# Pairs of attention heads in a two-block layer: norm factors, block order, bank use and fill of the head steps rearranged

## The chip, the cores and the metric

The kernel runs on one core of a Trainium2 chip. TensorE (PE in the profile), VectorE (DVE), ScalarE (ACT), GpSimd (POOL) and the queue that loads weights (SP) each run a list of instructions of their own and wait for each other on semaphores. The metric is the device time of one execution in microseconds.

## The reference

A sequence of 256 tokens of width 1024, held as two tiles of 128 tokens, passes through two blocks, in 32-bit precision.

- First block: a norm and one wide projection (3792 columns) give queries, keys and values of two kinds of attention. The first kind ("dsa", 8 heads with one shared key and value) keeps for each query the 64 keys with the highest score of an indexer of 8 heads; the second ("fox", 8 heads) adds sums of log forget gates to the logits. Each is gated by a silu and projected; the two are mixed by sigmoids of a merge projection, projected and added with a norm. Then comes a gated embedding.
- Second block, first layer: a projection, a pooling mixer (trailing means over 2, 4, 8 and 16 tokens and a small product for each of 4 groups) on 768 columns, attention of 4 heads to a memory of 256 tokens ("mem0") on the other 256, an output projection and an MLP of width 4096.
- Second layer: the same with "moba" attention in place of the pooling, 12 heads. With 256 tokens there is one block of keys, so this is plain causal attention. Its queries and keys are normed for each head, scaled by a gain and rotated. "mem1" is the memory attention of this layer; its queries and keys are normed for each head too.

For the normed heads the logits are `rms_norm(q)*gain . rms_norm(k)*gain / 8`, and softmax follows. The norm of a query is one factor for each token and head.

## The kernel before

**Products.** A weight unit is 512 rows of 512 columns. The queue SP loads it to `raw` (`load`, L446 on); ScalarE rounds it to `w_hi` (`split`, L673) and VectorE makes the rest `w_lo` (L1052); TensorE then does 24 products of 512 columns with the rounded and rest parts of the activations (`product`, L1558, the matmul at L1570). Four units are held in a ring: the call `unit(u)` in ScalarE's and VectorE's lists splits unit u+3. Two units make a block of 512 output columns in two of the eight accumulation banks. `evac` then scales and copies it out, the first tile on ScalarE (L722), the second on VectorE (L1079); `banks_free` makes TensorE wait for that before it writes these banks again, `blocks_read` before it reads the columns.

**Head steps.** Heads are handled in pairs, in step n of a run: the first (`RUN1`, steps 0 to 11: four of the indexer, four fox, four dsa pairs), the second (`RUN2`, 12 and 13: mem0), the third (`RUN3`, 14 to 21: two mem1 and six moba pairs). Each run has two steps more in which the last pairs end. All five engines walk the same steps. In step n TensorE issues `logits(n)` (L1713, first and second tile of queries, with the mask at L1728), `values(n-2)` (L1763, L1764), `qk_parts(n+1)`, which transposes queries and keys of the next pair (L1681), the fill, `gate_part` (L1692, transposes of the gate), and `transposes(n-1)` of the probabilities (L1741, L1745). ScalarE does the exponentials (`exps`, L788), `out_hi`, the copies of q and k (`copy_qk`, L763 to L767), splits and evacuations of the fill, the gate's tanh (L810) and half of the copies of the transposed probabilities (L815). VectorE does the maxima (`maxima`, L1192), `gate_product`, the normalisation (`normalise`, L1203), `out_lo`, the selection rounds of the indexer, splits and evacuations, `gate_sum` (L1239) and the other half of the copies (`copy_pt`, L1245).

**Fill.** `fill_of(n)` names the units of other products that TensorE does in step n: in the first run the rest of the wide projection and the merge projection, at its end both units of the fox branch; in the third run the last three moba blocks (units in steps 14 to 17, two each in 14 and 15), and in its last step half of the output projection.

**Banks.** The transposed probabilities of the first keys go to bank 2 (`b_t`), those of the second keys (`second_keys`) to the bank that also takes the second tile's logits of every second pair (banks 5 and 6, `b_s1`). So `logits(n)` waits, ahead of its second tile, for VectorE's copy of pair n-2. Bank 3 (`b_io`) takes `qk_parts` and `gate_part`.

**Norms of heads.** VectorE sums squares for each head (`head_squares`, L1119, L1120). GpSimd makes the factor by a power (L578; L591 for a pair of heads), multiplies queries or keys by factor and gain (`memq_norm` L592 and L594, `mem_norm` L600 and L601) or rotates them (`norm_and_rotate`, L610 to L616), in the order memq1, q0, k0, q1, k1, q2, k2 in the last layer. `qk_parts` waits for `memq_made` and `memk_made`, or for `moba_made`.

**Order of moba columns.** `MOBA_BLOCKS` pairs the ten pieces of 256 columns (0 to 2 are q, 3 to 5 k, 6 to 8 v, 9 the memory's queries) to blocks; `SQUARES_AT` says in which steps the sums of squares of q1, k1, q2 and k2 are taken.

**Pooling.** Unit U_POOL+2, `qk_parts` of the first mem0 pair, U_POOL+3, logits, and then in turn `pooled` (L1915, L1916), the pairs, `mixed` (L1923) into banks 0 and 1 for both halves of the groups, and the output projection. `groups(G_TOK0...)` transposes the pooled columns (L1630).

Of the kernel before, what the change touches and what calls it, by code (L numbers as in the profile page):

```python
# [18 lines left out]
ALU = mybir.AluOpType  # L19
# [54 lines left out]
N_SMALL = 13  # L74
# [63 lines left out]
def fill_of(n):  # L138

    def unit_of(first, block, i):  # L140
        return (first + i, block + i // 2, i % 2)
# [4 lines left out]
    if n == RUN1[-1] + 2:  # L146
        return [(U_BR + c, B_BR + c, 2) for c in range(2)]
    if n in MOBA_FILL:
        return [unit_of(U_MOBA + 2, B_MOBA + 1, i) for i in MOBA_FILL[n]]
    if n == RUN3[-1] + 2:  # L150
        return [(U_OUT1, B_OUT1, 0)]
    return []
# [4 lines left out]
MOBA_FILL = {14: (0, 1), 15: (2, 3), 16: (4,), 17: (5,)}  # L157
# [19 lines left out]
NORMED = ["memk1", "memk0", "memq0", "memq1", "q0", "k0", "q1", "k1", "q2", "k2"]  # L177
# [3 lines left out]
GAIN_PRE, GAIN_MIX, GAIN_MEM, GAIN_MLP = 0, 8, 24, 40  # L181


def build(nc, a, out):
    with ExitStack() as ctx:
# [28 lines left out]
        gain_cols = sb("gain_cols", [P, 56])  # L214
        gain_bc = sb("gain_bc", [P, D])
        head_gain = sb("head_gain", [P, 6, HD])
# [20 lines left out]
        b_hid = bank[4:8]  # L237

# [23 lines left out]
        pre_rows, gain_rows = memkv[0:8, 0, 0, 0:P], memkv[0:48, 0, 0, P:2 * P]  # L262
# [112 lines left out]
        def second_keys(n):  # L375

            return b_s1[n % 2][:, 0:2 * width0(n)], slice(2 * S, 2 * S + 2 * width0(n))

        def unit_source(u):
# [29 lines left out]
            if U_OUT1 <= u < U_FF1:  # L409
                return cut(a["w_out_2"][1], (u - U_OUT1) % 2, (u - U_OUT1) // 2)  # L410
# [12 lines left out]
        def landed(u):  # L423

            before = [v for v in range(u + 1) if land_slot(v) == land_slot(u)]
            return len(before) + sum(U_MOBA0 <= v < U_OUT1 for v in before)
# [19 lines left out]
        def _(sp):  # L446
            def load(u, slot, src, n):
# [4 lines left out]
                if len(src.shape) == 3:  # L452
# [41 lines left out]
        def _(gp):  # L494
# [10 lines left out]
                     (head_gain[:, 2:4, :], a["mem_q_gain_2"].partition_broadcast(P)),  # L505
                     (head_gain[:, 4:6, :], a["mem_k_gain_2"].partition_broadcast(P)),
# [74 lines left out]
            def memq_norm(what, gain):  # L581
# [3 lines left out]
                mean, r, power = (a_.rearrange("p (t n) -> p t n", t=NT) for a_ in  # L585
                                  (hstat[:, i, 0, :], hstat[:, i, 1, :], half[:]))
                v = normed_heads(what)
                for pr in range(2):
                    hs = slice(2 * pr, 2 * pr + 2)
                    link(gp.tensor_scalar(r[:, :, hs], mean[:, :, hs], 1.0 / HD, EPS, ALU.mult, ALU.add))  # L590
                    link(gp.tensor_tensor(r[:, :, hs], r[:, :, hs], power[:, :, hs], ALU.pow))  # L591
                    link(gp.tensor_tensor(v[:, :, hs], v[:, :, hs],  # L592
                                          r[:, :, hs].unsqueeze(3).to_broadcast([P, NT, 2, HD]), ALU.mult))
                    gp.tensor_tensor(v[:, :, hs], v[:, :, hs],  # L594
                                     gain.unsqueeze(1).unsqueeze(1).to_broadcast([P, NT, 2, HD]), ALU.mult)\
                      .then_inc(memq_made, 1)

            def mem_norm(what, gain, done):
                v = normed_heads(what)
                link(gp.tensor_tensor(v, v, head_factor(what), ALU.mult))  # L600
                gp.tensor_tensor(v, v, gain.unsqueeze(1).unsqueeze(1).to_broadcast([P, NT, 4, HD]), ALU.mult)\  # L601
                  .then_inc(done, 1)

            def norm_and_rotate(what):
# [5 lines left out]
                link(gp.tensor_tensor(scaled, v, head_factor(what), ALU.mult))  # L610
                gp.tensor_tensor(v, scaled, cos, ALU.mult).then_inc(*link.step())  # L611
                link(gp.tensor_tensor(by_sin, scaled, sin, ALU.mult))  # L612
# [8 lines left out]
            mem_norm("memk1", head_gain[:, 5, :], memk_made)  # L621
# [10 lines left out]
            for g in range(4):  # L632
                gp.dma_start(w_group[:, g], a["w_pool_group_2"][0, g].rearrange("(c p) n -> p c n", p=GC))\
                    .then_inc(pool_landed, 16)
            gp.wait_ge(sq_done, 10)
            rstd(4, D, NT, EPS)
            mem_norm("memk0", head_gain[:, 4, :], memk_made)
            memq_norm("memq0", head_gain[:, 2, :])
# [19 lines left out]
            memq_norm("memq1", head_gain[:, 3, :])  # L658
            for what in ("q0", "k0", "q1", "k1", "q2", "k2"):
# [7 lines left out]
        def _(act):  # L667
# [85 lines left out]
            def fill(n):  # L753
                for u, k, half_ in fill_of(n):
                    unit(u)
                    if half_ and BLOCKS[k] != "brb":
# [3 lines left out]
            def copy_qk(n):  # L760

                act.wait_ge(qk_tr, n + 1)
                ins = act.activation(qT[:], b_io[:, 0:S], ACT.Copy)  # L763
# [14 lines left out]
            def exps(n):  # L778
# [26 lines left out]
            def gate_tanh(g):  # L805
# [4 lines left out]
                act.activation(gate_t[:], b_io[:, 0:S], ACT.Tanh, scale=0.5).then_inc(gate_th, 1)  # L810
# [6 lines left out]
            def step(run, n):  # L817
# [1196 lines left out]
```

## Time and profile before

| | |
|---|---|
| median of 3 runs | 878.25 us (876.28 to 879.14) |
| the profiled execution | 881.29 us, span 879.5 us |
| granted TensorE clock, mean | 0.986 |
| TensorE busy | 829.1 us, 94% |
| VectorE, ScalarE, GpSimd busy | 527.8, 422.2, 125.2 us |
| weights and inputs moved | 140.55 MB, 160 GB/s |

The profile is of one execution; the span runs from its first to its last instruction. Busy time of TensorE is modelled, products overlap there by some 0.16 us, and so the distance between starts says what one costs. The three runs lie at about 59 to 204, 313 to 353 and 570 to 696 us of the span; the two MLPs, at 375 to 555 and 695 to 876, have next to no idle time on TensorE. Where a wait is named "issue" or "POOLq" the trace names no instruction that ended it.

### The profile page before, as it was taken

The page shows a single profiled execution, that of the slowest core. Times are in us where ns is not written, and L with a number is a line of the kernel's source. Part 1 is how long each engine was busy: PE and PEld are TensorE (multiplying, and loading weights), DVE is VectorE, ACT ScalarE, POOL GpSimd, SP SyncE. Part 2 cuts the span into 40 slices and gives each one's busy share as a digit, 9 for nine tenths or more (in the row PEclk, how much of TensorE's full clock was granted, in tenths as well). Part 3 has the DMA queues.
Part 4 walks back from the last instruction along what each step waited for, and adds up shares of the span by engine and source line. Part 5 has one row for each costly group of instructions (what it writes and reads, how often), then busy time and mean ns, then how long its engine had stood idle before and what let it go on. Part 6 is the DMA issues. An engine that isn't in the chain of part 4 may idle for free. (4 is left out here: it accounts for less than half of the span.)

```text
span 879.5 us, 11676 instructions
## 1 busy us (share of the span) xinstructions
PE 829.1 (94%) x4506; PEld 705.6 (80%) x4506; DVE 527.8 (60%) x640; ACT 422.2 (48%) x619; POOL 125.2 (14%) x158
## 2 busy tenths in 40 slices
PE   6999989989999969999999999998868999999998
PEld 6988867768878756899999998876645899999996
DVE  5546878666686655655555555677765565555552
ACT  7345745553655444454444444553545544444440
POOL 2400200000021350030000000087730010000000
PEclk9999999999999979999999999999989999999999
DMA  8941452236646541446555555444211455556541
GB/s 319 307 144 38 143 192 96 97 132 215 224 143 232 187 151 42 130 159 195 190 189 191 191 191 190 141 147 161 80 48 48 144 192 192 191 191 191 191 143 48
DMA packets 76053, 140.55 MB, mean 160 GB/s; under 512 B 2728, under 2 KB 22384, under 8 KB 76016
## 3 DMA queue, kind: packets, MB, share of 16 engines
q1 hardware_dynamic: 73984, 134.03, 45.6%
q0 software_dynamic: 1872, 5.94, 2.1%
q8 instruction: 25, 0.41, 0.2%
q14 instruction: 12, 0.10, 0.0%
q10 hardware_dynamic: 160, 0.07, 0.0%
HBM read 138.99 MB, written 1.05 MB: 159 GB/s over the span
## 5 line engine op out<-in xcount | busy, mean ns | idle before, releaser
L1052 DVE TENSOR_TENSOR w_lo<-raw,w_hi 128x2048 fp32r<-128x2048 f32 (+2 forms) x69 | 156.3, 2270 | 71.3 <-ACT w_hi L673 71.2
L673 ACT ACTIVATE w_hi<-raw 128x2048 fp32r<-128x2048 f32 (+2 forms) x69 | 129.9, 1885 | 81.5 <-PE bank L1570 56.7
L1458 DVE TENSOR_TENSOR w_lo<-raw,w_hi 128x2048 fp32r<-128x2048 f32 x48 | 110.1, 2294 | 91.6 <-ACT w_hi L970 91.6
L1570 PE MATMUL bank<-w_hi,b_hi 128*128 128x512 f32 x376 | 148.6, 395 | 1.6 <-issue 1.6
L1570 PE MATMUL bank<-w_hi,a_hi 128*128 128x512 f32 (+2 forms) x376 | 147.0, 391 | 1.6 <-issue 1.2
L1570 PE MATMUL bank<-w_lo,b_hi 128*128 128x512 f32 x376 | 146.6, 390 | 0.0
L1570 PE MATMUL bank<-w_hi,b_lo 128*128 128x512 f32 x376 | 146.5, 390 | 0.0
L1876 PE MATMUL bank<-a_hi,w_hi 128*128 128x256 f32 x512 | 145.3, 284 | 1.1 <-ACT tok L948 1.1
L1876 PE MATMUL bank<-a_hi,w_lo 128*128 128x256 f32 x512 | 144.9, 283 | 0.0
L1876 PE MATMUL bank<-a_lo,w_hi 128*128 128x256 f32 x512 | 144.9, 283 | 0.0
L1570 PE MATMUL bank<-w_hi,a_lo 128*128 128x512 f32 (+2 forms) x376 | 143.1, 381 | 0.0
L1570 PE MATMUL bank<-w_lo,a_hi 128*128 128x512 f32 (+2 forms) x376 | 142.9, 380 | 0.0
L970 ACT ACTIVATE w_hi<-raw 128x2048 fp32r<-128x2048 f32 x48 | 92.2, 1922 | 98.5 <-PE bank L1570 64.7
L1876 PEld LDWEIGHTS bank<-a_hi,w_hi 128*128 128x128 f32 x512 | 98.2, 192 | 2.0 <-DVE w_lo L1052 1.5
L1876 PEld LDWEIGHTS bank<-a_lo,w_hi 128*128 128x128 f32 x512 | 98.2, 192 | 0.5
L1876 PEld LDWEIGHTS bank<-a_hi,w_lo 128*128 128x128 f32 x512 | 98.2, 192 | 0.0
L1570 PEld LDWEIGHTS bank<-w_hi,b_hi 128*128 128x128 f32 x376 | 70.7, 188 | 16.3 <-issue 1.9
L1570 PEld LDWEIGHTS bank<-w_hi,b_lo 128*128 128x128 f32 x376 | 70.6, 188 | 14.9
L1570 PEld LDWEIGHTS bank<-w_lo,b_hi 128*128 128x128 f32 x376 | 70.7, 188 | 13.7
L1570 PEld LDWEIGHTS bank<-w_hi,a_hi 128*128 128x128 f32 x376 | 71.6, 191 | 12.3 <-issue 2.2
L1570 PEld LDWEIGHTS bank<-w_hi,a_lo 128*128 128x128 f32 x376 | 71.4, 190 | 11.7
L1570 PEld LDWEIGHTS bank<-w_lo,a_hi 128*128 128x128 f32 x376 | 71.6, 190 | 10.1
(238 smaller groups left out, 913.5 us busy)
## 6 DMA issues: line engine op xcount, KB each, us to landing
raw<-in_w_ff SPq DMA_DIRECT2D x64, 1024.0 KB, 5.1
raw<-in_w_out SPq DMA_DIRECT2D x12, 1024.0 KB, 5.1
raw<-in_w_in_moba SPq DMA_DIRECT2D x20, 512.0 KB, 4.7
raw<-in_w_merge SPq DMA_DIRECT2D x8, 1024.0 KB, 5.3
raw<-in_w_in SPq DMA_DIRECT2D x6, 880.0 KB, 7.4
m<-in_w_in SPq DMA_DIRECT2D x6, 880.0 KB, 8.8
raw<-in_w_mem_kv SPq DMA_DIRECT2D x4, 1024.0 KB, 5.3
raw<-in_w_ple_gate SPq DMA_DIRECT2D x4, 1024.0 KB, 5.1
```

What stands on the lines that cost most here:

```text
L673: act.activation(w_hi[:, slot, 0:n], landing[land][:, 0:n], ACT.Copy).then_inc(hi_ready, 1)
L970: act.activation(w_hi[:, (base + c) % RING, :], raw[:, (base + c) % RAW, :], ACT.Copy)\
L1052: dve.tensor_tensor(w_lo[:, v % RING, 0:n], landing[land_slot(v)][:, 0:n], w_hi[:, v % RING, 0:n].bitcast(F32), ALU.subtract).then_inc(lo_ ...
L1458: dve.tensor_tensor(w_lo[:, (base + c) % RING, :], raw[:, (base + c) % RAW, :], w_hi[:, (base + c) % RING, :].bitcast(F32), ALU.subtract). ...
L1570: ins = pe.matmul(banks[t][:, 0:n], xa[:, k0 + k, ts], wa[:, slot, w], start=first and k == 0 and q == 0, stop=last and k == kts - 1 and q ...
L1876: ins = pe.matmul(b_hid[f][:, 0:S], wa[:, slot, w], xa[:, 4 * half_ + k, :], start=half_ + k + q == 0, stop=half_ == 1 and k == 3 and q == 2)
```

## The change

- `second_keys` is now bank 3 for every pair. `logits(n)` no longer waits for a copy; `qk_parts(n)` waits for VectorE's copy of pair n-3, and `transposes(n)` for the copy of q and k of pair n+2. The gate's transposes go to bank 2, ahead of the fill; `transposes` waits for `gate_sum`, which VectorE now does ahead of the selection and the fill.
- In a step TensorE issues `qk_parts(n+1)` ahead of `values(n-2)`. ScalarE does `copy_qk(n+1)` ahead of the relus or exponentials, the tanh next, then `out_hi`.
- The queries of mem and moba heads are not multiplied by their norm factor. The factor times 1/8 is the scale of the exponential and of the maximum's negative (`query_factor`). For the memory heads the product of both gains scales the copy of the transposed queries, one column of `gain_cols`; moba's gains stay in the rotation tables. GpSimd's order in the last layer is q0, k0, memq1, q1, k1, q2, k2, and memk0 is normed ahead of the pooling's row norm.
- `MOBA_BLOCKS` is regrouped, `SQUARES_AT` with it. The first unit of the third moba block runs before step 14, with `qk_parts(14)` in its middle; units follow one a step, the last in halves; a unit of the output projection follows in quarters in steps 20 to 23. That projection takes its rows in the order of `OUT1_KTILES`, so that pairs that end late come late, and its units are loaded by two DMAs each.
- At the end of the first run each of the two extra steps has one unit of the fox branch with `values` in its middle; the dsa branch waits for the last pairs inside its products.
- Pooling: `qk_parts(first)` in the middle of U_POOL+2, logits inside U_POOL+3, pairs and `pooled` in a new order, the second half of `mixed` in banks 4 and 6, the first transposes of pooled columns after all mixing.

The diff, cut to its core:

```diff
+BR_FILL = {12: 0, 13: 1}
+MOBA_FILL = {14: (1,), 15: (2,), 16: (3,), 17: (4,), 18: (5, range(0, 2)), 19: (5, range(2, 4))}
+OUT_FILL = {20: 0, 21: 1, 22: 2, 23: 3}
-SQUARES_AT = {15: (("q1", B_MOBA + 1), ("k1", B_MOBA + 1)), 16: (("q2", B_MOBA + 2),), 18: (("k2", B_MOBA + 3),)}
-MOBA_BLOCKS = [(0, 9), (3, 6), (1, 4), (2, 7), (5, 8)]
+SQUARES_AT = {15: (("k1", B_MOBA + 1), ("q2", B_MOBA + 1)), 17: (("k2", B_MOBA + 2),)}
+MOBA_BLOCKS = [(0, 3), (1, 9), (2, 4), (5, 6), (7, 8)]
...
         def second_keys(n):
-            return b_s1[n % 2][:, 0:2 * width0(n)], slice(2 * S, 2 * S + 2 * width0(n))
+            return b_io[:, 0:2 * width0(n)], slice(2 * S, 2 * S + 2 * width0(n))
+        def query_factor(n, t):
+            kind, j = HEADS[2 * (n - N_IDX)]
+            i = NORMED.index(f"memq{kind[3]}" if kind[:3] == "mem" else f"q{j // 4}")
+            return hstat[:, i, 1, 4 * t + j % 4:4 * t + j % 4 + 2]
...
+            def query_power(what):
+                i = NORMED.index(what)
+                gp.wait_ge(head_sum, i + 1)
+                r = hstat[:, i, 1, :]
+                link(gp.tensor_scalar(r, hstat[:, i, 0, :], HD * EPS, None, ALU.add))
+                return gp.tensor_tensor(r, r, half[:], ALU.pow)
...
-            memq_norm("memq1", head_gain[:, 3, :])
-            for what in ("q0", "k0", "q1", "k1", "q2", "k2"):
+            norm_and_rotate("q0")
+            norm_and_rotate("k0")
+            query_power("memq1").then_inc(memq_made, 1)
+            for what in ("q1", "k1", "q2", "k2"):
                 norm_and_rotate(what)
...
-                        ins = act.activation(prob_of(n, t)[:, h, :], logits_of(n, t)[:, h, :], ACT.Exp, scale=SCALE,
+                        factor = SCALE if pr < N_GATES else query_factor(n, t)[:, h:h + 1]
+                        ins = act.activation(prob_of(n, t)[:, h, :], logits_of(n, t)[:, h, :], ACT.Exp, scale=factor,
...
             def step(run, n):  # ScalarE
+                if n + 1 in run:
+                    copy_qk(n + 1)
                 if n in run:
                     relus(n) if n < N_IDX else exps(n)
-                if n - 2 in run and n - 2 >= N_IDX and n < run[-1] + 2:
-                    out_hi(n - 2)
-                if n + 1 in run:
-                    copy_qk(n + 1)
...
                     link(dve.tensor_reduce(mx[:, pr, t, :], logits_of(n, t), AX.X, ALU.max))
+                        if kind_of(n)[:3] == "mem":
+                            dve.wait_ge(memq_made, int(kind_of(n)[3]) + 1)
+                        ins = dve.scalar_tensor_tensor(nmx[:, pr, t, :], mx[:, pr, t, :], -1.0, query_factor(n, t),
+                                                       ALU.mult, ALU.mult)
...
             def qk_parts(n):
-                gates_before = min(max(n - 1 - N_IDX - 1, 0), N_GATES)
-                if gates_before:
-                    pe.wait_ge(gate_cp, gates_before)
+                if n - 3 >= N_IDX:
+                    pe.wait_ge(pt_cp_v, n - 3 - N_IDX + 1)
...
             def logits(n):
-                    elif n - 2 >= N_IDX:
-                        pe.wait_ge(pt_cp_v, n - 2 - N_IDX + 1)
...
             def transposes(n):
+                if pr < N_GATES:
+                    pe.wait_ge(gate_cp, pr + 1)
...
+                last = next(r[-1] for r in (RUN1, RUN2, RUN3) if n in r)
+                pe.wait_ge(qk_cp, min(n + 2, last) + 1)
...
             def step(run, n):  # TensorE
+                if n > run[-1]:
+                    (fill_,) = fill_of(n)
+                    if len(fill_[3]) == 4:
+                        one_fill(fill_, {2: lambda: values_and_gate(n)})
+                    else:
+                        one_fill(fill_)
+                        values_and_gate(n)
+                    if n - 1 in run:
+                        transposes(n - 1)
+                    return
+                logits(n)
                 if n + 1 in run:
                     qk_parts(n + 1)
+                if n - 2 in run:
+                    values_and_gate(n)
...
-            product(U_POOL + 2, (U_POOL + 2) % RING, a_hi, a_lo, 0, banks_of(B_POOL + 1), True, False)
-            blocks_read(B_POOL)
-            qk_parts(first)
+            product(U_POOL + 2, (U_POOL + 2) % RING, a_hi, a_lo, 0, banks_of(B_POOL + 1), True, False,
+                    mid={2: lambda: qk_parts(first)})
+            product(U_POOL + 3, (U_POOL + 3) % RING, a_hi, a_lo, 4, banks_of(B_POOL + 1), False, True,
+                    mid={0: both(lambda: logits(first), lambda: qk_parts(second)), 3: lambda: logits(second)})
...
-            dense(U_MOBA, B_MOBA, a_hi, a_lo, ((), first_parts(RUN3[0], B_POOL + 1)))
-            blocks_read(B_MOBA)
+            dense(U_MOBA, B_MOBA, a_hi, a_lo)
+            banks_free(B_MOBA + 1)
+            product(U_MOBA + 2, (U_MOBA + 2) % RING, a_hi, a_lo, 0, banks_of(B_MOBA + 1), True, False,
+                    mid={2: lambda: qk_parts(RUN3[0])})
```

## Rows read from the trace of the kernel before

**Rows 1.** The page, section 1: busy time of each engine.
```profile
PE 829.1 (94%) x4506; PEld 705.6 (80%) x4506; DVE 527.8 (60%) x640; ACT 422.2 (48%) x619; POOL 125.2 (14%) x158
```

**Rows 2.** Three windows: length, busy (instructions) of PE, PEld, DVE, ACT, POOL, clock, DMA.
```profile
59.00:204.00 145.00, 134.06 (x651) 107.40 (x650) 103.25 (x230) 77.26 (x153) 6.12 (x16) 1.00 0.37 126
...
313.00:353.00 40.00, 30.12 (x138) 22.75 (x138) 21.15 (x38) 14.56 (x34) 10.31 (x11) 0.87 0.28 100
...
570.00:696.00 126.00, 108.57 (x466) 80.05 (x465) 86.20 (x136) 61.82 (x134) 58.63 (x50) 0.95 0.32 106
```

**Rows 3.** PE's waits, 59 to 204: us, times, longest.
```profile
PE bank L1713 <- DVE probT L1245: 5.5, 4, 2.6
...
PE bank L1570 <- issue: 2.8, 2, 1.6
...
PE bank L1763 <- DVE probT L1245: 1.7, 1, 1.7
...
PE bank L1713 <- ACT proj L722: 0.8, 1, 0.8
```

**Rows 4.** PE's waits, 313 to 353.
```profile
PE bank L1681 <- POOL proj L594: 8.0, 1, 8.0
...
PE bank L1763 <- issue: 1.8, 1, 1.8
```

**Rows 5.** PE's waits, 570 to 696.
```profile
PE bank L1681 <- POOLq L619: 6.9, 2, 4.4
...
PE bank L1713 <- DVE probT L1245: 4.1, 4, 2.2
...
PE bank L1763 <- DVE probT L1245: 2.8, 1, 2.8
...
PE bank L1713 <- ACT k_own L767: 2.7, 2, 1.4
```

**Rows 6.** PE's timeline, a moba step: start, us, line, operation.
```profile
637.67 0.60 PE L1741 MATMUL bank<-ident,prob 128*128 128x128 f32 x4
...
638.32 0.60 PE L1713 MATMUL bank<-k_own,qT 128*128 128x256 f32 x2
...
639.24 1.12 PE L1713 MATMUL bank<-k_own,qT 128*128 128x512 f32 x2 [0.21 <-DVE probT L1245]
...
640.31 1.02 PE L1763 MATMUL bank<-probT,proj 128*128 128x512 f32 x2
...
642.04 0.49 PE L1741 MATMUL bank<-ident,tok 128*128 128x128 f32 x3
```

**Rows 7.** PE's timeline, after the stand of 313 to 321.
```profile
322.80 0.63 PE L1570 MATMUL bank<-w_lo,a_hi 128*128 128x512 f32 x1
...
327.23 0.40 PE L1570 MATMUL bank<-w_hi,a_hi 128*128 128x512 f32 x1
...
327.46 0.39 PE L1570 MATMUL bank<-w_lo,a_hi 128*128 128x512 f32 x1
```

**Rows 8.** Groups of DVE by shape, 570 to 696: busy us, mean ns.
```profile
L1052 DVE TENSOR_TENSOR w_lo<-raw,w_hi 128x2048 fp32r<-128x2048 f32 x13 | 31.2, 2396 | 11.9 <-ACT w_hi L673 11.9
...
L1192 DVE TENSOR_REDUCE mx<-bank 128x2 f32<-128x512 f32 x10 | 6.9, 686 | 5.3 <-PE bank L1728 5.3
...
L1119 DVE TENSOR_TENSOR m<-proj 128x512 f32<-128x512 f32 x7 | 5.3, 750 | 0.5
...
L1203 DVE TENSOR_SCALAR prob<-prob,prec 128x256 f32<-128x256 f32 x10 | 6.1, 656 | 0.0
```

**Rows 9.** ACT's timeline, end of the last merge block.
```profile
184.38 1.27 ACT L733 ACTIVATE m<-bank,stat 128x512 f32<-128x512 f32 x2 [2.37 <-PE bank L1570]
```

**Rows 10.** Groups of POOL by shape, 570 to 660.
```profile
L578 POOL TENSOR_TENSOR hstat<-hstat,half 128x8 f32<-128x8 f32 x6 | 10.2, 1698 | 0.5
...
L616 POOL TENSOR_TENSOR proj<-proj,m 128x256 f32<-128x256 f32 x6 | 6.5, 1089 | 0.0
...
L614 POOL TENSOR_TENSOR proj<-proj,m 128x256 f32<-128x256 f32 x6 | 4.4, 741 | 0.5
```

More of the change, by code:

```diff
@@ L73 @@
 N_UNITS = U_FF1 + 4 * FF
-N_SMALL = 13
+N_SMALL = 15
 N_EARLY = 2
@@ L138, in fill_of, with unit_of @@
 def fill_of(n):
-    def unit_of(first, block, i):
-        return (first + i, block + i // 2, i % 2)
+    def unit_of(first, block, i, ks=range(4)):
+        return (first + i, block + i // 2, i % 2, ks)
     if n in IN_FILL:
@@ L237, in build, with bank_mixed @@
         b_hid = bank[4:8]
+        def bank_mixed(q, t):
+            return (bank[t], bank[4 + 2 * t])[q]
         def group_bank(g):
@@ L425, in landed @@
             before = [v for v in range(u + 1) if land_slot(v) == land_slot(u)]
-            return len(before) + sum(U_MOBA0 <= v < U_OUT1 for v in before)
+            return len(before) + sum(U_MOBA0 <= v < U_FF1 for v in before)
         def unit_size(u):
@@ L1248, in step @@
                 done = n - 2 in run and n - 2 >= N_IDX
+                if n > run[-1]:
+                    for u, k, half_, ks in fill_of(n):
+                        if 0 in ks:
+                            unit(u)
                 if n in run:
                     add_scores(n) if n < N_IDX else maxima(n)
-                if done and n - 2 - N_IDX < N_GATES and n < run[-1] + 2:
+                if done and n - 2 - N_IDX < N_GATES:
                     gate_product(n - 2)
@@ L1254, in step @@
                     normalise(n)
-                if done and n < run[-1] + 2:
+                if done:
                     out_lo(n - 2)
-                for u, k, half_ in fill_of(n - 1):
+                if gate_at(n) is not None:
+                    gate_sum(gate_at(n))
+                for u, k, half_, ks in fill_of(n - 1):
                     if half_ and BLOCKS[k] == "merge":
@@ L1473, in mlp, with out_projection @@
                 unit(base + 4 * FF - 1)
-            def out_projection(u, k, gx, gain, filled=False):
-                if not filled:
-                    unit(u)
+            def out_projection(u, k, gx, gain):
+                unit(u)
                 unit(u + 1)
@@ L1510, in _ @@
             unit(U_POOL + 3)
+            maxima(first)
+            normalise(first)
+            maxima(second)
             block_done(U_POOL + 3)
             evac(B_POOL + 1)
-            maxima(first)
-            copy_d(0)
-            normalise(first)
-            maxima(second)
-            copy_d(1)
             normalise(second)
             copy_pt(first)
+            copy_d(0)
             out_lo(first)
+            copy_d(1)
             copy_pt(second)
@@ L1557, in _, with product @@
         def _(pe):
-            def product(u, slot, hi, lo, k0, banks, first, last, n=CB, kts=4, col=0, used=True, mid=()):
+            def product(u, slot, hi, lo, k0, banks, first, last, n=CB, kts=4, col=0, used=True, mid=(), ks=None):
                 pe.wait_ge(lo_ready, u + 1)
                 pitch = n if kts == 4 else D
-                for k in range(kts):
+                for k in ks or range(kts):
                     if k in mid:
@@ L1938, in _ @@
             pooled(0)
-            logits(second)
+            values(first)
             pooled(1)
-            transposes(first)
-            values(first)
             transposes(second)
```

255 lines of the change are left out of this document (130 added, 125 removed).

## The prediction

> **What bounds the kernel now.** I read the page's busy shares first. TensorE is busy 829 of 879.5 us [rows 1], so no change of order can be worth more than the 50 us in which it stands, plus what a low clock costs. Next came the windows. The three runs of head steps hold most of that: 10.9 us of idle in 59 to 204, 9.9 in 313 to 353, 17.4 in 570 to 696 (length less PE busy) [rows 2]. The granted clock is 1.00, 0.87 and 0.95 in them: after the long stands it falls to the lower of its two levels (1.2 GHz, against 2.4), where one product is busy 0.63 us, and 0.39 to 0.40 later [rows 7]. Products start 0.23 us apart at the full clock, so a unit of 24 takes 5.5 us. In 313 to 353 some eleven slow products and four transposes cost about 2.7 us; in 570 to 696, 5% below full clock on 126 us is 6.3 at most, and I count 5.
>
> Then the waits of TensorE in each stretch, which name who came last. First run: the second logits matmul waits for VectorE's copy of the transposed probabilities (5.5 us, 4 times), fills wait for a bank (2.8, twice), values for the copy (1.7), the first step for a block's rows (0.8) [rows 3]. Second run: one stand of 8.0 for GpSimd's query norm, one of 1.8 before the values [rows 4]. Third run: 6.9 for GpSimd's rotation, 4.1 and 2.8 for copies, 2.7 for copies of k [rows 5].
>
> **The change part by part.** The work of TensorE stays what it is: as many products, logits, transposes and values. So each part is worth the stand that it removes, less what is late next.
>
> *No logits bank waits for copies.* A moba step's small work runs from 637.67 to 642.04 [rows 6]: transposes, first logits, second logits (behind a wait of 0.21), values, query and key transposes. The second keys' transposes now land in the bank of q and k, so the copy is awaited one place later, by the next `qk_parts`, after the second logits: about 1.1 us more room. The gate's transposes and `gate_sum` go ahead of the fill, so the copy no longer stands behind tanh and gate sum on VectorE. In the first run three of the four waits (0.9, 1.0, 1.0) go; of the longest, 2.6, I let 0.7 go, because VectorE's two weight splits, 2.4 us each [rows 8], still stand before that copy. That is 3.6 us.
>
> *Drain steps.* The values' wait of 1.7 goes behind half a unit. In its place the first branch fill waits for ScalarE's tanh of the last merge block, 1.27 us [rows 9], of which transposes (0.65 [rows 6]) hide half: 0.7 comes back. The second branch fill shares its bank with the first and still waits for VectorE: of 1.6 I leave 1.4. With the end-of-run wait hidden, the drain gives 1.8 in all.
>
> *ScalarE copies q and k ahead of the relus and exponentials.* The copy must wait for transposes issued after the logits, so the relus of the last indexer step end some 1.6 us later, and with them scores, forget sums and the next maxima on VectorE, on whose block evacuation TensorE already stands 1.2 us in the first fox step (one of the two in [rows 3]). I cost this at 0.9 after the 0.8 of the first step, which now needs no block rows until later. First run: 3.6 + 1.8 - 0.9 = 4.5 us gained; ends 2 (the copies come later still) and 8.5 (10.9 less the 1.4 and 1.0 that remain).
>
> *Pooling.* The norm of the memory queries becomes one power on GpSimd (1.7 us [rows 10]) and is needed only by the maxima, so the stand of 8.0 goes. What is late next: `qk_parts(first)` now sits in the middle of unit U_POOL+2, which ran before the stand, and waits for the evacuation of the block before; its factor and VectorE's split (2.4 us [rows 8]) put that 1.8 us after the old start of the stand. So TensorE stands 4.6 us, 2.7 us of products earlier, and is 3 us ahead afterwards. Then VectorE orders it: two splits, first maxima (4 operations, 1.7 us [rows 8]), exponentials, normalise. The second logits share a bank with the first and wait 0.5; `pooled(0)` needs the last block evacuated behind the second exponentials, 1.7; the group of pooled columns is now transposed after the mixing, and the output product waits 1.4 for its split, which mixing used to cover. Against that the 1.8 before the values goes, and most of the 2.7 of low clock. Sum: 3 + 1.8 + 2.7 - 0.5 - 1.7 - 1.4 = 3.9, call it 4; ends 0 (the clock falls all the same, VectorE a split later) and 8.4 (no wait after the 4.6).
>
> *Regrouped moba blocks and fill in quarters.* GpSimd rotates q0 and k0 at once after the first block and does one power for memq1 instead of norm and gain; `qk_parts(16)` finds its rows made, and the 6.9 goes. Every step has a unit, half or quarter to fill, so the waits on copies and k (4.1 + 2.8 + 2.7) have cover, and the low clock goes with its cause: 17.4 + 5 = 22.4, and some 3 of restarts after waits, at most 25.5 in all.
> What is late next is VectorE. Step 15 holds two maxima (0.69 + 0.3 each with its scaling), about 1.1 of waiting for exponentials, a normalise of four at 0.3 to 0.66, two sums of squares of 1.4, a split of 2.4, a copy of 0.7 [rows 8]: about 10.5 us, where TensorE has 8.4 (unit 5.5, logits 1.6, transposes 0.9 and 0.4 [rows 6, 7]). Steps 14, 16 and 17 come to 7 to 9.5 against 7.6 to 10. Besides, `maxima(14)` now waits on VectorE for memq1's factor, queued on GpSimd behind q0 and k0 (6 and 7 operations at the mean there, 58.6 us for 50 or 1.17 [rows 2]: 7 and 8.2 us), and block evacuation, splits and copies are queued behind it; it comes near 591, where `logits(14)` ends near 589. Done by hand, step by step, the fill of step 15 waits 1.9 for its bank, `qk_parts(17)` 2.8 for the copy, the short steps 19 to 23 together 2, and the MLP 0.6 for its split, because the residual's transposes come later. That is 7.3 off 25.5: 18 us gained. Ends: 12 (each VectorE step 1.5 us longer in four steps) and 25.
>
> *At nothing.* Exp with a scale per row: its bias is per row already, and ScalarE has 62 of 126 us busy [rows 2]; at 0.1 us on 72 of them it stays cover. Two more small constant DMAs on POOL's queue (four for two) are awaited by work that begins tens of us later; two DMAs a unit for the output weights: the moba weights come so today. Ends of each 0 and 0.5.
>
> **Sum.** 4.5 + 4 + 18 = 26.5. The profiled execution took 881.3 us, of which the span is 879.5; it lies 3.0 above the median of 878.25. So 854.8 for such an execution, 851.8 on the scale of the median: 852.
>
> GpSimd's last addition takes 1.09 us in the mean where its twin of the same shape takes 0.74 [rows 10]: some of them meet something on VectorE. The Trainium skill, SBUF — State Buffer, section "SBUF: two separate sides", says that both engines share one pair of ports as an exclusive lock, and the loser waits for the whole instruction. By that rule the operation that meets a 2.4 us split is longer by most of it, and the trace agrees in size; it speaks against a change that packs the same GpSimd work closer to the splits, and the last rival is its working out.
>
> **The rivals.**
> 1. *VectorE is the bound of the third run.* For: its load above, and 86 of 126 us busy already [rows 2]; in 106 it would be 81%. Against: only steps 14 to 17 are loaded so. Gain there 8 instead of 18, pooling 2, first run 4.5: 864.
> 2. *Nearly all stands go.* For: four of the named waits are of 2.6 us or less, and fill is moved to them. Against: VectorE's order is strict, and each copy stands behind a split. 8 + 7 + 24 = 39: 839.
> 3. *It doesn't do what it says:* the copies hold `qk_parts` as they held the logits, and the stand for GpSimd moves to VectorE's maxima. For: both waits remain, one place on. Against: that place has 1.1 us, or a unit, before it. With 0 in the first run, 0 in pooling and no more than 2 in the third: 876.
> 4. *Slower: GpSimd, packed closer against VectorE, becomes the bound of the third run.* Its 41 operations from q0 to k2 (three q of 6, three k of 7, memq1 of 2) come to 48 us at that mean of 1.17. `qk_parts(20)` needs k2 some 63 us after q0 starts. With a further 1.1 us on each (nearly half of them meeting a whole split of 2.4) it is 93, and with 5 of waiting for k2's block 35 us late, against 26.5 gained: 878.25 + 8.5 = 887. It decides from about 0.9 us more each. Against: today's mean already holds what such meetings cost, 0.35 on an addition and nothing on its twin [rows 10].
>
> **How the numbers follow.** Forecast, 845 to 860: 0.58. Rival 1, 860 to 870: 0.17. Rival 2, 836 to 845: 0.13. Rival 3: 0.05, over half of it within 0.3% of before (0.3% is about what a measurement of this kernel tells from no change). Rival 4: 0.07. The range that holds 8 in 10 is 840 to 869, from the middle of rival 2 to the far end of rival 1. Faster by over 0.3%: 0.58 + 0.17 + 0.13 + 0.02 = 0.90; within: 0.03; slower: 0.07.
>
> **What would show it.** In the profile after: no wait of a logits matmul for probT, and those left under `qk_parts`; in the pooling no stand over 5 us, and that one before the first q transposes; in the third run no wait on POOL, short ones on VectorE in steps 15 and 16, and a clock near 1.00. The stretch from the end of the first moba block to the MLP is 125 us now and would be 107. The forecast is wrong if GpSimd still ends TensorE's waits, if VectorE's copies come over 2 us after their transposes in most steps of the third run, or if the first run is not shorter.

## The result and the profile after

The changed kernel takes 872.65 us in the median of 7 runs (869.45 to 873.48), the kernel before 879.14 beside it: a ratio of 0.9917, 95% interval 0.9896 to 0.9939. It is faster by 0.8%, some 7 us, and not by the 26.5 that were forecast; the range of 840 to 869 doesn't hold it. The profiled execution spans 870.8 us against 879.5.

TensorE's busy time on the page, answering [rows 1]:

```profile
PE 830.6 (95%) x4506; PEld 708.5 (81%) x4506; DVE 522.3 (60%) x641; ACT 423.8 (49%) x619; POOL 112.7 (13%) x143
```

Windows of the kernel after (length; busy time and instructions of PE, PEld, DVE, ACT, POOL; granted clock; DMA): three that answer to [rows 2], then three short ones behind stands in the third run.

```profile
61.00:202.00 141.00, 136.27 (x660) 110.39 (x659) 104.74 (x233) 77.29 (x153) 6.16 (x16) 0.99 0.38 128
309.00:348.00 39.00, 33.15 (x151) 25.18 (x152) 21.18 (x38) 15.38 (x34) 1.93 (x2) 0.91 0.29 99
564.00:687.00 123.00, 107.68 (x464) 79.72 (x463) 80.42 (x136) 64.37 (x134) 51.63 (x41) 0.94 0.35 113
597.00:603.00 6.00, 4.90 (x13) 3.92 (x14) 4.27 (x12) 4.10 (x9) 0.00 (x0) 0.55 0.50 175
638.00:645.00 7.00, 6.04 (x20) 4.45 (x21) 4.03 (x13) 3.75 (x13) 0.00 (x0) 0.76 0.47 150
656.00:662.00 6.00, 5.31 (x18) 3.71 (x19) 3.66 (x13) 2.89 (x11) 0.00 (x0) 0.72 0.55 175
```

The first run is nearly free of idle time now (141.0 less 136.3, against 10.9 before) [rows 2], but the third run still has 15 us of it, and its clock is 0.94 where it was 0.95. The lower clock follows three stands there (0.55, 0.76, 0.72).

What TensorE waited for in the kernel after (us in total, times, longest), first run, answering [rows 3]:

```profile
PE bank L1601 <- issue: 3.5, 4, 1.9
PE bank L1601 <- ACT m L751: 0.7, 1, 0.7
```

Pooling, answering [rows 4]:

```profile
PE bank L1713 <- DVE proj L1105: 4.3, 1, 4.3
PE bank L1962 <- ACT proj L740: 1.9, 1, 1.9
PE bank L1601 <- DVE b_lo L1086: 1.5, 1, 1.5
```

Third run, answering [rows 5]:

```profile
PE bank L1601 <- issue: 5.3, 1, 5.3
PE bank L1797 <- DVE probT L1274: 4.3, 2, 4.0
PE bank L1713 <- DVE probT L1274: 3.5, 1, 3.5
PE bank L1743 <- ACT prob L812: 1.4, 1, 1.4
PE bank L1923 <- DVE a_lo L1090: 0.5, 1, 0.5
```

No logits matmul waits for a copy any more, and none waits for GpSimd. In their place stand a fill (5.3), the transposes of queries and keys (L1713, 3.5) and values (L1797, 4.0).

To see where the time went, I took five marks on TensorE's timeline in every profile: the product behind the first 48, the first transposes after the first run, the first transposes ahead of the pooling, and the first product of each of the two MLPs. The lengths between marks (us; each from one profiled execution; what lies between and behind the stretches stays within 0.1, what lies ahead of them is told at the end). The seven runs of the changed kernel lie within 4.0 us, so medians that are 1 to 2 us apart say little:

| kernel | median, us | first run | pooling | first MLP and third run |
|---|---|---|---|---|
| before | 879.1 | 191.2 | 85.0 | 319.2 |
| after | 872.7 | 185.3 | 83.2 | 316.2 |
| after, once more | 872.1 | 185.4 | 80.7 | 318.1 |
| memq1's factor early | 869.4 | 185.3 | 84.6 | 314.7 |
| splits under the exponentials | 863.7 | 185.4 | 84.4 | 306.4 |
| both | 858.8 | 185.3 | 84.3 | 303.5 |
| no late rotation | 869.8 | 185.4 | 84.8 | 311.7 |
| exponentials first | 867.9 | 182.9 | 83.2 | 315.3 |
| evacuation before split | 871.0 | 185.3 | 80.5 | 317.6 |
| banks back | 881.5 | 189.8 | 81.2 | 322.8 |
| pooling order | 868.1 | 185.4 | 79.3 | 316.6 |
| all orders | 849.0 | 181.0 | 77.9 | 301.3 |
| all orders, squares spread | 849.5 | 181.0 | 80.3 | 301.6 |
| all orders, no late rotation | 846.4 | 181.1 | 80.2 | 297.1 |

So the first run gained 5.9 (forecast 4.5), the pooling 1.8 in one profile and 4.3 in the other (forecast 4), the third run 3.0 and 1.1, where 18 was forecast. The five kernels from "memq1's factor early" to "exponentials first" leave the pooling's instructions as they are and took 83.2 to 84.8 there, a gain of 0.2 to 1.8; so the 4.3 is the exception. The question is, above all, the third run.

GpSimd's timeline there shows the first cause (start, us, operation): q0's two operations of 128x512, k0 from its sums on, and at 587.02 the factor of memq1.

```profile
569.33 3.00 POOL L627 TENSOR_TENSOR m<-proj,m 128x512 f32<-128x512 f32 x1
572.42 3.23 POOL L628 TENSOR_TENSOR proj<-proj,m 128x512 f32<-128x512 f32 x1
...
577.81 0.20 POOL L598 TENSOR_SCALAR hstat<-hstat 128x8 f32<-128x8 f32 x1 [0.20 <-DVE hstat L1146]
...
582.45 1.27 POOL L623 TENSOR_TENSOR proj<-m 128x512 f32<-128x512 f32 x1
...
587.02 1.66 POOL L608 TENSOR_TENSOR hstat<-hstat,half 128x8 f32<-128x8 f32 x1
```

VectorE's timeline shows what that factor holds, and the second cause, in the short steps:

```profile
568.89 2.29 DVE L1078 TENSOR_TENSOR w_lo<-raw,w_hi 128x2048 fp32r<-128x2048 f32 x1 [0.43 <-ACT w_hi L691]
572.08 2.41 DVE L1078 TENSOR_TENSOR w_lo<-raw,w_hi 128x2048 fp32r<-128x2048 f32 x1 [0.90 <-ACT w_hi L691]
...
582.23 0.69 DVE L1214 TENSOR_REDUCE mx<-bank 128x2 f32<-128x512 f32 x1 [0.75 <-PE bank L1743]
588.79 0.17 DVE L1220 SCALAR_TENSOR_TENSOR nmx<-mx,hstat 128x2 f32<-128x2 f32 x1 [5.88 <-POOL hstat L608]
...
591.60 3.54 DVE L1232 TENSOR_SCALAR prob<-prob,prec 128x256 f32<-128x256 f32 x4
595.06 2.28 DVE L1078 TENSOR_TENSOR w_lo<-raw,w_hi 128x2048 fp32r<-128x2048 f32 x1
597.26 0.74 DVE L1105 TENSOR_SCALAR proj<-bank,stat 128x512 f32<-128x512 f32 x1
...
601.43 1.14 DVE L1232 TENSOR_SCALAR tok<-tok,prec 128x256 f32<-128x256 f32 x4
...
632.64 2.67 DVE L1232 TENSOR_SCALAR prob<-prob,prec 128x128 f32<-128x128 f32 x4
...
636.12 2.29 DVE L1078 TENSOR_TENSOR w_lo<-raw,w_hi 128x2048 fp32r<-128x2048 f32 x1
638.44 0.42 DVE L1274 COPY probT<-bank 128x256 f32<-128x256 f32 x1
...
653.69 2.29 DVE L1078 TENSOR_TENSOR w_lo<-raw,w_hi 128x2048 fp32r<-128x2048 f32 x1 [0.60 <-ACT w_hi L691]
656.02 0.42 DVE L1274 COPY probT<-bank 128x256 f32<-128x256 f32 x1
```

The first maximum is taken at 582.23, and its scaling waits 5.88 for memq1's factor. Everything of VectorE's step stands behind it: normalisation, split, and at 597.26 the evacuation for which the fill of step 15 waits till 598. Further down, the copies of transposed probabilities (L1274, at 638.44 and 656.02) each stand behind a split of 2.29 that nobody needs yet. TensorE's stands of 3.5 and 4.0 end with those two copies.

### The profile page after: what moved, and what is told of

It reads as the page before. It is cut to its first block, busy times and chain, and to the rows that moved or that the text cites. A ratio compares the mean times of both kernels' runs of the same rounds, so it can differ in the third digit from the quotient of the medians.

```text
span 870.8 us, 11685 instructions
## 1 busy us (share of the span) xinstructions
PE 830.6 (95%) x4506; PEld 708.5 (81%) x4506; DVE 522.3 (60%) x641; ACT 423.8 (49%) x619; POOL 112.7 (13%) x143
## 4 chain that ended last, share of the span: by engine, by line
PE 56%; ACT 3%; DVE 2%; issue 1%; POOL 1%; ACTq 0%; DVEq 0%; POOLq 0%
PE bank L1601 29%; PE bank L1923 21%; PE bank L1797 1%; ACT prob L812 1%; ACT w_hi L691 1%; DVE w_lo L1078 1%; PE bank L1661 1%; PE bank L1798 1%; PE bank L1615 1%; PE bank L1970 1%; PE bank L1743 1%; PE bank L1713 0%; PE bank L1962 0%; DVE prob L1232 0%; PE bank L1773 0%
## 5 line engine op out<-in xcount | busy, mean ns | idle before, releaser
L1601 PE MATMUL bank<-w_hi,a_hi 128*128 128x512 f32 (+2 forms) x376 | 149.9, 399 | 8.4 <-issue 7.9
L1601 PEld LDWEIGHTS bank<-w_hi,b_lo 128*128 128x128 f32 x376 | 70.7, 188 | 15.2
```

What stands on the lines that cost most here:

```text
L1601: ins = pe.matmul(banks[t][:, 0:n], xa[:, kt, ts], wa[:, slot, w], start=first and k == 0 and q == 0, stop=last and k == kts - 1 and q == 2)
```

## The experiments

My theory (A): the time is lost to order in the queues: memq1's factor behind k0 on GpSimd, and splits ahead of the copies on VectorE. Rival (B): VectorE's own load bounds these steps, with operations that GpSimd lengthens; the normalisation at 591.60 takes 3.54 for four where it takes 1.14 at 601.43.

**memq1's factor early.**

```diff
             norm_and_rotate("q0")
+            query_power("memq1").then_inc(memq_made, 1)
             norm_and_rotate("k0")
-            query_power("memq1").then_inc(memq_made, 1)
```

> GpSimd makes memq1's factor between q0 and k0 instead of behind both; nothing else changes against the changed kernel (872.7 us). Theory A (order in the queues): VectorE's wait of 5.9 us ahead of the first maxima of the third run shrinks to under 1, and with it go TensorE's stand of 1.4 before the logits of step 15, most of that of 5.3 before the fill of step 15 (up to 2.5 may stay, VectorE's load) and the 2.0 of low clock behind it: 6 us faster than the changed kernel, 865 to 868. Rival B (VectorE's own load, its operations lengthened by GpSimd's, sets these steps): the wait goes, but the normalisation and splits fill the time; at most 2 us faster, 870 to 873.

869.39 us, ratio to before 0.9873 (0.984 to 0.9905): 3 faster than the changed kernel, between the two theories. TensorE's waits in the third run of that kernel:

```profile
PE bank L1797 <- DVE probT L1274: 4.3, 2, 4.0
PE bank L1713 <- DVE probT L1274: 3.5, 1, 3.5
PE bank L1713 <- issue: 3.4, 1, 3.4
PE bank L1601 <- issue: 1.7, 1, 1.7
```

The 5.3 is 1.7 now and the 1.4 is gone, as A has it. But a wait of 3.4 appears at `qk_parts(17)` (L1713, from 600.5 to 604.0; the trace names no instruction, and VectorE's copy of step 15 ends at 603.9): the next late thing had been covered by the first. Those are the two waits that the prediction had put there, at 1.9 and 2.8: its working of this step is near, once the factor isn't late.

**Splits under the exponentials.** In `step` of VectorE, and without them in `fill`:

```diff
                     add_scores(n) if n < N_IDX else maxima(n)
+                if n - 1 in RUN3:
+                    for u, k, half_, ks in fill_of(n - 1):
+                        if 0 in ks:
+                            unit(u)
```

> In the third run VectorE's split of a step is done one step later, between the maxima and the normalisation, where VectorE waits 2.0 to 2.7 us for ScalarE's exponentials; the rest as in the changed kernel (872.7 us). Theory A: the split no longer stands ahead of the copies of transposed probabilities, so TensorE's stands of 3.6 (queries and keys of step 20's pair) and 4.0 (values in step 21) go, and 3.4 of low clock behind them; the wait for memq1 stays: 8 to 11 us faster, 862 to 865. Rival B: the normalisation that GpSimd lengthens (2.7 for four in step 18 against 1.0 elsewhere) holds the copies as before: at most 3 faster, 869 to 872.

863.70, ratio 0.9809 (0.9783 to 0.9835): 9 faster, as A expects. Waits in the third run:

```profile
PE bank L1605 <- issue: 3.1, 1, 3.1
...
PE bank L1801 <- ACT probT L839: 1.7, 1, 1.7
PE bank L1717 <- DVE probT L1274: 1.3, 1, 1.3
```

The 3.5 is 1.3, and at the values ScalarE's copy, behind its own split, ends a stand of 1.7 in place of VectorE's 4.0.

**Both.**

> Both edits together: memq1's factor ahead of k0, and VectorE's splits of the third run under the exponentials. Theory A: the gains add up, and the later split also clears the fill of step 15: 14 to 18 us faster than the changed kernel, 855 to 859, the third run (end of the first moba block to the MLP) 16 us shorter. Rival B: 4 us faster at most, 868 to 872.

858.84, ratio 0.9762 (0.9746 to 0.9779): 13.8 faster, which is just short of A's 14. The third run is 12.7 and 14.6 shorter than in the two profiles of the changed kernel, where A had 16. B is out as the main cause. One wait of TensorE for GpSimd is new; it ends when k2 is rotated:

```profile
PE bank L1717 <- POOLq L635: 1.8, 1, 1.8
```

**No late rotation**, in GpSimd's list, for q1, k1, q2 and k2:

```diff
-                norm_and_rotate(what)
+                gp.wait_ge(head_sum, NORMED.index(what) + 1)
+                if what[0] == "q":
+                    link(query_power(what))
+                gp.sem_inc(moba_made, 1)
```

> Leaves out GpSimd's rotation and key norm of q1, k1, q2 and k2 (only the factors of the queries are made), so those pairs are computed from columns that are not rotated and keys that are not normed; all of GpSimd's work behind step 15 is gone. Theory A: the wait for memq1 and the two splits ahead of the copies stay; only the lengthened operations shrink (normalisation of step 18 from 2.7 to 1.0, some of the four in step 14 from 3.5): 2 us faster than the changed kernel, 869 to 872. Rival B (GpSimd on VectorE's operations costs the time): 9 us or more faster, below 864.

869.79, ratio 0.9886 (0.9869 to 0.9904): 2.9 faster by the medians, 4.5 and 6.4 by the marks of the two profiles of the changed kernel. More than A's 2, far from B's 9. The waits that A names are still there, the one of step 15 shorter:

```profile
PE bank L1803 <- DVE probT L1280: 4.3, 2, 3.9
PE bank L1607 <- issue: 3.4, 1, 3.4
PE bank L1719 <- issue: 3.2, 3, 2.4
```

**Exponentials first.** ScalarE's `copy_qk(n + 1)` goes behind `relus(n)` or `exps(n)`.

> ScalarE does the relus or exponentials of a step ahead of the copies of q and k again, as in the kernel before; the rest as in the changed kernel (872.7 us). Theory A: the copies wait for transposes that TensorE issues behind both logits, and hold the first exponentials of the first run back (VectorE waits 2.6 us for them in the first fox step); without that the block evacuation on VectorE comes earlier, and the stand of 1.9 in step 5 with its 1.6 of low clock goes: 2 to 4 us faster, 869 to 871, all of it in the first run. Rival B: the copies then come late for the logits of the next step, which wait in the short steps of the third run: no gain, or up to 3 us slower, 872 to 876.

867.85, ratio 0.9846 (0.9827 to 0.9865): 4.3 faster than the changed kernel on this chip (872.11). 2.5 of it lie in the first run, so the new order cost 2.5 there and not the 0.9 of the prediction. The third run gains some as well, though its logits then wait 3.3 once for the copy of k.

**Evacuation before split** (both engines; VectorE's lines are shown), and the first maxima ahead of a split:

```diff
             unit(U_POOL)
-            unit(U_POOL + 1)
             block_done(U_POOL + 1)
             evac(B_POOL)
             head_squares("memq0", B_POOL)
+            unit(U_POOL + 1)
```

> Pooling alone: ScalarE and VectorE evacuate the first pooling block ahead of the split that stood before it, VectorE also does the first maxima ahead of its next split; the rest as in the changed kernel (872.7 us). Theory A (order in the queues): the stand of 4.3 ahead of the first query transposes falls to about 1, and the maxima come 2.3 earlier: 3 to 5 us faster, 868 to 870. Rival B: the norm factor of the memory queries, or the unit whose split now is late, takes its place: at most 1 faster, 871 to 873.

870.98, ratio 0.9883 (0.9859 to 0.9907): 1 faster, as B has it. The stand before the transposes fell to 0.4, and 2.8 came up before the first logits, for ScalarE's copy behind its split.

**Banks back.** `second_keys` is `b_s1[n % 2]` again; `logits` waits for the copy of pair n-2, `qk_parts` and `transposes` lose their new waits.

> Undoes the bank part alone: the transposed probabilities of the second keys go to the second tile's logits bank again, the logits wait for VectorE's copy and the query and key transposes don't; the rest as in the changed kernel (872.7 us). Theory A: in the first run the four waits of the logits come back as far as the gate sum, now ahead of the selection, doesn't cover them: 2 to 4 us slower there; in the third run the same copies are awaited about 1.1 us sooner: 1 to 3 more; 875 to 879. Rival B (the gain of the first run came from the order of gate and tanh, not from the bank): no change within 1 us, 872 to 874.

881.53, ratio 0.9997 (0.9982 to 1.0012): the whole gain is gone. The waits of the third run:

```profile
PE bank L1743 <- DVE probT L1274: 12.8, 6, 4.8
PE bank L1601 <- issue: 5.3, 1, 5.3
```

The logits wait for copies for 12.8 in six places. With all other parts in place, the bank is worth 9 us: 4.5 in the first run, 4.7 to 6.6 in the third. Against the kernel before, the other parts gain 1.4 in the first run and 3.8 in the pooling here and lose 3.6 in the third run, so that nothing clear of the spread is left.

**The changed kernel again.**

> The changed kernel once more, beside the kernel before on this chip: 0.992 of its time, as measured. In the profile the first products (from 10.6 us on) last either 10.0 us, as in the profile of before, or 12.0, as in that of after: if they can differ between executions of one kernel, the 1.9 us there are no part of the change.

872.11, ratio 0.9910 (0.9877 to 0.9944). The time repeats; the first products took 11.5. The pooling's window, in the same columns as above, shows the full clock this time:

```profile
308.60:347.60 39.00, 33.68 (x166) 25.58 (x167) 20.75 (x39) 17.37 (x36) 1.93 (x2) 1.00 0.26 87
```

**Pooling order**: the edit above, and ScalarE's `copy_qk(first)` ahead of a split, `evac(B_POOL + 1)` ahead of `exps(second)`, VectorE's `copy_pt(first)` ahead of `normalise(second)`, `groups(G_TOK0, ...)` ahead of `mixed(2)`.

> Pooling alone, once more, the rest as in the changed kernel: the evacuation of the first block ahead of the split (as in the run before), and ScalarE copies the first pair's queries and keys ahead of its next split, evacuates the second block between the two pairs' exponentials, VectorE copies the first transposed probabilities ahead of the second normalisation, and the first pooled columns are transposed ahead of mixing their second half. Theory A (each stand is set by what is queued ahead): of the stands left in the run before, 2.8 ahead of the first logits, 1.9 ahead of the pooled means and 1.5 ahead of the output product, at least 4.5 goes: 5 to 6 us faster than the changed kernel, 866 to 868. Rival B (the chain of maxima, exponentials, normalisation itself is the length): the time comes back at the transposes of the probabilities; 1 to 2 faster, 870 to 871.

868.10, ratio 0.9862 (0.9824 to 0.9901): 4 faster than the changed kernel, where A expected 5 to 6. Waits of the pooling:

```profile
PE bank L1743 <- ACT prob L812: 3.7, 1, 3.7
PE bank L1713 <- DVE proj L1105: 1.1, 1, 1.1
```

Of the stands one is new and longer: the second pair's logits wait 3.7 for the exponentials of the first, as they share a bank. There the chain itself is the length, as B says.

**All orders together**, with ScalarE's splits of steps 18 and 20 and one VectorE split of step 5 behind the copies.

> All edits of order together on the changed kernel: memq1's factor ahead of k0, VectorE's splits of the third run under the exponentials, exponentials ahead of the copies of q and k, the pooling order of the run before, ScalarE's splits of steps 18 and 20 and one VectorE split of step 5 behind the copies of transposed probabilities. Theory A: 13.8 (first two) + 4.3 less what overlaps (3.5) + 5 + 2 (a stand of 1.7 in step 21 and one of 1.7 in step 6) = 24 us faster than the changed kernel, 847 to 851, near the 852 that was forecast for it. Rival B (VectorE's load is the bound by now): no more than 3 below the run with the first two edits, 855 to 858.

848.95 us, ratio 0.9650 (0.961 to 0.9689): the fastest kernel here that computes everything, 23 us below the changed kernel and 32 below the one before, which took 880.59 on this chip. A had 847 to 851. The three stretches have a full clock:

```profile
60.00:198.00 138.00, 135.37 (x666) 110.05 (x665) 105.82 (x233) 77.92 (x153) 6.17 (x16) 1.00 0.40 134
304.00:339.00 35.00, 30.81 (x152) 23.38 (x151) 20.25 (x36) 16.19 (x37) 3.90 (x2) 1.00 0.30 104
554.00:662.00 108.00, 101.67 (x464) 76.30 (x463) 88.19 (x136) 64.72 (x134) 54.24 (x41) 1.00 0.39 128
```

**Squares spread**: q2's in `SQUARES_AT[16]`.

> The kernel with all edits of order, and the sum of squares of q2 in step 16 instead of 15. Theory A: VectorE's step 15 (10 us against 9.4 of TensorE) is 1.4 shorter, and the stand of 3 us ahead of the transposes in step 16 shrinks by 1.4, of which step 16 gives part back: 0 to 1.4 faster than without it. Rival B: it comes back whole in step 16: no change.

849.45, ratio 0.9647 (0.9609 to 0.9686): no change. The stand of 2.6 in step 16 is 1.4, and 1.1 comes up in step 17.

**All orders, no late rotation.**

> The kernel with all edits of order, leaving out GpSimd's rotation and key norm of q1, k1, q2 and k2 as before. What is left then of GpSimd's weight on VectorE: theory A (order was the loss; the sharing now costs what VectorE's longer operations leave uncovered in steps 15 to 18, about 1.5 to 2 us of normalisation in each, and the wait for k2): 3 to 6 us faster than with the rotation. Rival B (sharing costs nothing): within 1 us.

846.38, ratio 0.9609 (0.9572 to 0.9646): 2.6 faster by the medians, 4.2 in the third run. VectorE's normalisation of one of the two probability buffers in the third run, first with the rotation, then without it (busy, mean ns):

```profile
L1234 DVE TENSOR_SCALAR prob<-prob,prec 128x256 f32<-128x256 f32 x10 | 8.3, 881 | 0.0
```

```profile
L1240 DVE TENSOR_SCALAR prob<-prob,prec 128x256 f32<-128x256 f32 x10 | 4.9, 542 | 0.0
```

So GpSimd's later rotations cost some 4 to 6 us of the third run by the marks, some 3 by the medians, in either order of the queues. That holds the 1.8 for which TensorE waits for k2 in the kernel with all orders as in that with both edits: without the rotation this wait is gone. What q0 and k0 cost is not in it, since every kernel here makes those. So sharing with GpSimd is a part, not the main cause.

## Why the prediction was wrong

**The step that failed** is, above all, the sum of the third run: "Done by hand, step by step, the fill of step 15 waits 1.9 for its bank, `qk_parts(17)` 2.8 for the copy, the short steps 19 to 23 together 2, and the MLP 0.6 [...] That is 7.3 off 25.5: 18 us gained." The mechanism, VectorE next late, was right; the sizes were not: 15.2 us of stands were measured for 7.3. The low clock that was to go stayed, here and in the pooling.

- *Step 15.* Measured: 5.3 at the fill and 1.4 before the logits, 6.7 for 4.7. The prediction had the factor of memq1 2 us behind the logits; it came 5.9 behind the first maximum. It priced q0's six operations at the mean of 1.17, 7 us. They took 10.6 (10.4 in the second profile): the two of 128x512 took 3.00 and 3.23, where one of k0's took 1.27 beside no split. VectorE's splits ran at 568.89 and 572.08, just there. So it had the last rival's mechanism and price in hand and spread it over a mean. The Trainium skill, SBUF — State Buffer, section "SBUF: two separate sides", says that the loser waits for the whole instruction; the 1.7 to 2.0 more beside a split of 2.3 agree with that. So do the eleven profiles in which GpSimd does all its rotations: in the third run each of its 48 operations of 128x512 that began inside a split ended 0.9 to 1.2 us behind the split's end, and the other 117 took 1.04 to 1.38.
- *Short steps.* Measured 3.5 + 4.0 + 0.4 = 7.9 for 2. In steps 18 and 20 TensorE has half a unit or a quarter, 2.6 or 4.0 us less of products than a unit (5.7, 3.1 and 1.7), and reaches the next wait that much sooner; the split of 2.3 ahead of the copy, which a whole unit covered, lies open. The prediction counted the splits in VectorE's load, and in the first run as standing before the copy, but not here.
- *Low clock.* "Goes with its cause": behind three stands, of 5.3, 3.5 and 4.0, it comes back. The fill of step 15 takes 7.7 where a whole unit takes 5.7 in step 14 (6.1 in steps 16 and 17), and the two short steps lose 1.6 and 1.8 (from the end of the stand to the next transposes, against the step beside it): some 5 in all, as much as the 5 counted before.
- *Pooling.* Its sum counted "most of the 2.7 of low clock" as gained. The clock there was 0.87 before; it is 0.91 in the first profile of the changed kernel, 0.87 to 0.91 in the five other kernels with this pooling, and 1.00 in the second profile alone. In six of these seven the gain is 0.2 to 1.8, about the 4 less this term; the low end of 0 had said so ("the clock falls all the same").

25.5 less 15.2 of stands and some 5 of clock leaves some 5; 3.0 and 1.1 were measured, so 2 to 4 us more stayed than these two terms. The restarts, put at 3 in the 25.5, would fit, but no run shows them by themselves. With the two orders mended the third run is 15.7 shorter than before (303.5), and with all of them 17.9 (301.3): the 18 could be had, but it stood behind the order in three engines' lists, in part the change's own. No run has these orders without the change, so what they would have given the kernel before is not known.

**What was right.** The logits lost their four waits and the first run gained 5.9: ends 2 and 8.5, value 4.5. That the value is so near is in part luck: ScalarE's copies ahead of the exponentials were priced at 0.9 and cost 2.5, so the other parts gained 8.4 for 5.4, and the two errors cancel in part. The drain's waits, 0.7 for the tanh and 1.4 for the shared bank, measured 0.70 and 0.86. In the pooling the stands were right: 4.6 was 4.3, 1.7 was 1.9, 1.4 was 1.5, 0.5 was 0.3.

**The rivals.** Rival 3 came nearest: 876 for 872.65, with no more than 2 gained in the third run. Its mechanism is there: VectorE's maxima wait 5.88 for GpSimd, and `qk_parts` waits 3.5 for a copy as the logits did. It fails in the first run (5.9 gained, not 0), and the run with the banks back shows that the bank does what the change says: the copies then hold the logits for 12.8 in the third run. VectorE was late (rival 1), but by place, not by load: it is busy 80 of 123 us, and 88 of 108 in the faster kernel with all orders. GpSimd (rival 4) is not the bound: its 41 operations took 51.6 us, 1.26 each, for 1.17 and the 0.9 more from which that rival decides. It ends no wait of TensorE in the changed kernel, yet its two long operations make up 3.7 of VectorE's 5.9, and once the queues are mended it is late itself, by the 1.8 for k2.

**The signs.** Of the three signs of a wrong forecast none came: GpSimd ends no wait of TensorE, VectorE's copies come over 2 us after their transposes in two steps of the third run and not in most, and the first run is shorter. Two late steps and one late factor were enough. The signs that did speak were the clock, 0.94 and not near 1.00, and stands that were not short.

## What to carry to other kernels

When a wait moves to "the next late engine", ask what stands ahead, in that engine's list, of the one operation awaited; put long work that nobody needs soon, a weight split here, under the engine's own waits. A mean duration hides two prices: an operation known to run beside a split takes the long one. The kernel before shows both: the additions with the mean of 1.09 took 0.73 to 0.79 five times, and once, begun inside a split of 596.54 to 599.28, this:

```profile
597.09 2.77 POOL L616 TENSOR_TENSOR proj<-proj,m 128x256 f32<-128x256 f32 x1
```

And where fill is dealt in quarters, go through the steps that have a quarter, since whatever a whole unit covered lies open there.

## What was not expected of the hardware

The first products, from 10.6 us on, take 10.0 to 10.1 us in six of the fourteen profiles and 11.3 to 12.0 in eight, whatever the kernel. First the kernel after, then that with memq1's factor early, whose instructions are the same there:

```profile
10.57 3.27 PE L1630 MATMUL bank<-w_hi,a_hi 128*128 128x440 f32 x8 [0.99 <-ACT w_hi L691]
```

```profile
10.57 1.85 PE L1630 MATMUL bank<-w_hi,a_hi 128*128 128x440 f32 x8 [0.99 <-ACT w_hi L691]
```

The first eight products take 3.27 or 1.85. The granted clock reads 1.00 in both, so the rows don't say why. Their starts lie 0.38 and 0.21 us apart; in step 15, at the lower clock, those of 512 columns start 0.43 apart, which makes 0.37 for 440, an estimate. So the long start looks like the lower clock, but that isn't shown. The profile of before had the short start and that of after the long one: 1.9 us that are no part of the change.

A low clock can cost nothing: in the profile of after, the fill of step 5 took 10.1 instead of 8.6, and in the second profile of the same kernel it took 8.6 and `qk_parts` waited 1.6 behind it, till 115.8; VectorE's copy, behind two splits and an evacuation, ends at 115.7. The first run is 185.3 and 185.4, as VectorE sets the pace there. And a stand of like length need not bring the low clock: in the pooling, the window with the stand of 3.2 in the second profile shows 1.00, that with a stand of 3.1 in the kernel with exponentials first 0.91.
